# Hybrid decoder block on one core: four more up tiles in wide products, four staging buffers for the first down tiles

### What is the reference?

```python
# D_MODEL = 2048, SEQ = 512, D_FF = 5632
up = rmsnorm(h, g_ffn[layer]) @ w_up[layer]
up = causal_depthwise_conv(up, conv_w[layer], conv_b[layer])     # width 3
gate, val = jnp.split(up, 2, axis=-1)
h = h + (jax.nn.silu(gate) * val) @ w_down[layer]
```

```python
q = rmsnorm(split_heads(sb_q, SB_HEADS), g_q[layer])
k = rmsnorm(split_heads(sb_k, SB_HEADS), g_k[layer])
```

### Which lines change?

`WIDE` goes from 7 to 3, so tiles 3 to 6 use the wide form too. `PAIRED` stays at 7: in tiles 3 to 6 VectorE still forms the sums of weight blocks slot by slot, from tile 7 on for two slots at once. The first sixteen down results go round four staging buffers in place of two; the two new ones lie where the raw product of tiles 6 and 7 will stand, so `product` of these tiles waits until sixteen results have landed. ScalarE's copies of the down results are ordered anew in tiles 2 to 6, the first slot of every wide tile takes its products in the order 0, 2, 3, 4, 5, 6, 1, and in the second head of the first stage ScalarE rounds two units' weights one step earlier, ahead of the inverse roots.

```diff
--- before.py
+++ after.py
@@ -121,7 +121,8 @@
 PRODUCTS = [(A11, B11, 0, 0), (S2, T2, 0, 1), (A12, B21, 1, 0), (S4, B22, 1, 1),
             (A22, T4, 2, 0), (S1, T1, 2, 1), (S3, T3, 3, 0)]
 DVE_STEPS4 = 7
-WIDE = 7
+WIDE = 3
+PAIRED, STAGES_FIRST, FIRST = 7, 4, 16
 WIDE_PRODUCTS = [(A11, B11), (S2, T2), (S3, T3), (A22, T4), (S1, T1), (A12, B21), (S4, B22)]
 EARLY = 3
 
@@ -264,6 +265,7 @@
     y_gate, y_val = sb("y_gate", SEQ, tile[10] + 64), sb("y_val", SEQ, tile[11] + 64)
     stage = [sb(f"stage{j}", SEQ, c0 + 64 + T * j) for j in range(STAGES)]
     assert c0 + 64 + STAGES * T <= c1
+    stage_first = stage + [sb(f"stage_first{j}", SEQ, s_at[6 + j]) for j in range(STAGES_FIRST - STAGES)]
     stage_end = [sb(f"stage_end{j}", SEQ, R2 + T * j) for j in range(END_STAGES)]
     part_sum = sb("part_sum", LAST * SEQ, R2 + T * END_STAGES)
     last_out = sb("last_out", LAST * SEQ, R2 + T * (END_STAGES + LAST))
@@ -347,7 +349,7 @@
     s_raw_ready, s_hi_ready, s_ready = sem("s_raw_ready"), sem("s_hi_ready"), sem("s_ready")
     down_out = sem("down_out")
     added = [sem(f"added{j}") for j in range(STAGES + END_STAGES)]
-    stage_free = sem("stage_free")
+    landed = sem("landed")
     part_sum_in, half_done, last_ready, last_stored = (
         sem("part_sum_in"), sem("half_done"), sem("last_ready"), sem("last_stored"))
     act_step, dve_step = sem("act_step"), sem("dve_step")
@@ -375,7 +377,7 @@
 
     def sums_before(n):
 
-        alone = UPS[min(n, START_F[WIDE])]
+        alone = UPS[min(n, START_F[PAIRED])]
         return alone + (UPS[n] - alone) // 2
 
     def exists(n):
@@ -383,10 +385,14 @@
 
     def stage_of(d):
 
+        if d < FIRST:
+            return stage_first[d % STAGES_FIRST], added[d % STAGES_FIRST], 16 * (d // STAGES_FIRST + 1)
         if d < END:
-            return stage[d % STAGES], added[d % STAGES], 16 * (d // STAGES + 1)
+            j = d % STAGES
+            return stage[j], added[j], 16 * (FIRST // STAGES_FIRST + (d - FIRST) // STAGES + 1)
         j = (d - END) % END_STAGES
-        return stage_end[j], added[STAGES + j], 16 * ((d - END) // END_STAGES + 1)
+        before = FIRST // STAGES_FIRST if j < STAGES_FIRST - STAGES else 0
+        return stage_end[j], added[STAGES + j], 16 * (before + (d - END) // END_STAGES + 1)
 
     def cols_at(t, at_, stride):
 
@@ -660,7 +666,6 @@
                 pool.wait_ge(h_stored[j], 16 * KT // 2)
 
 
-            pool.sem_inc(stage_free, STAGES)
             seen = 0
             for d, c in DOWNS[:-LAST]:
                 buf, done, _ = stage_of(d)
@@ -669,7 +674,7 @@
                 while seen < (d if d < END else d - END_STAGES + 2):
                     _, done, value = stage_of(seen)
                     pool.wait_ge(done, value)
-                    pool.sem_inc(stage_free, 1)
+                    pool.sem_inc(landed, 1)
                     seen += 1
             for d in range(seen, len(DOWNS) - LAST):
                 _, done, value = stage_of(d)
@@ -860,7 +865,11 @@
             def phase1_body(i):
                 for hh in range(HEADS_PER_BODY):
                     for p in range(HEAD_UNITS):
-                        split_ahead(0, i, BODY1, hh * HEAD_UNITS + p)
+                        early = i == 0 and hh == 1
+                        if not (early and p in (3, 5)):
+                            split_ahead(0, i, BODY1, hh * HEAD_UNITS + p)
+                        if early and p in (2, 4):
+                            split_ahead(0, i, BODY1, hh * HEAD_UNITS + p + 1)
                         if not i == hh == 0:
                             head_steps(i, hh - 1, HEAD_UNITS + p)
                         head_steps(i, hh, p)
@@ -1030,10 +1039,13 @@
             def take_down(n, d, slots_done):
 
                 act.wait_ge(slot_done, slots_done)
-                if d < END:
-                    act.wait_ge(stage_free, d + 1)
+                if d < FIRST + STAGES:
+                    if d >= STAGES_FIRST:
+                        act.wait_ge(landed, d - STAGES_FIRST + 1)
+                elif d < END:
+                    act.wait_ge(landed, d - STAGES + 1)
                 elif d >= END + END_STAGES:
-                    act.wait_ge(stage_free, STAGES + d - END_STAGES + 1)
+                    act.wait_ge(landed, d - END_STAGES + 1)
                 act.activation(stage_of(d)[0][:, :], down_bank(d)[:, :], ACT.Copy).then_inc(down_out, 1)
 
             act.sem_inc(down_out, GROUP)
@@ -1048,7 +1060,13 @@
                 slots_done = place(n)[0]
                 if wide(f) and q == KP:
                     low_halves(f, False)
-                if f >= WIDE - 1 and f < FT - 1 and q > KP:
+                if 2 < f < PAIRED and q == 0:
+                    for d in (GROUP * (f - 2) - 2, GROUP * (f - 2) - 1):
+                        take_down(n, d, slots_done)
+                if 2 <= f < 6 and q == KP + 1:
+                    for d in (GROUP * (f - 2), GROUP * (f - 2) + 1):
+                        take_down(n, d, slots_done)
+                if 6 <= f < FT - 1 and q > KP:
                     take_down(n, GROUP * (f - 2) + q - KP - 1, slots_done)
                 if n not in hi_made:
                     hi_slot(n + 3)
@@ -1077,24 +1095,20 @@
                         silu(n, f - 1)
                     if q == 6:
                         s_high(n, f - 1)
-                if 2 < f < WIDE and q in (2, 4):
-                    take_down(n, d0 - 2 + (q == 4), slots_done)
-                if f >= WIDE and q == 2:
+                if f >= PAIRED and q == 2:
                     take_down(n, d0 - 1, slots_done)
                 if 2 <= f < 6:
-                    if q == KP:
-                        p1_copy(n, f)
-                    if q == KP + 1:
-                        conv_term(n, f, 0)
-                        conv_term(n, f, 1)
-                        take_down(n, d0, slots_done)
-                        take_down(n, d0 + 1, slots_done)
-                if 6 <= f < FT - 1:
                     if q == KP:
                         if wide(f):
                             low_halves(f, True)
                         else:
                             p1_copy(n, f)
+                    if q == KP + 1:
+                        conv_term(n, f, 0)
+                        conv_term(n, f, 1)
+                if 6 <= f < FT - 1:
+                    if q == KP:
+                        low_halves(f, True)
                     if q == KP + 2:
                         conv_term(n, f, 0)
                     if q == KP + 3:
@@ -1723,7 +1737,7 @@
 
                 if not exists(n) or not is_up(n) or summed(n):
                     return
-                both = n >= START_F[WIDE]
+                both = n >= START_F[PAIRED]
                 if both and n % 2:
                     return
                 at_, ring, loads = place(n)
@@ -1876,6 +1890,8 @@
                 fn = f
                 dve.wait_ge(silu_ready, fn + 1)
                 dve.wait_ge(dve4_step, fn * DVE_STEPS4 + 7)
+                if f in (6, 7):
+                    dve.wait_ge(landed, FIRST)
                 dve.tensor_tensor(s_raw[f % 8][:, :], y_gate[:, :], y_val[:, :],
                                   ALU.mult).then_inc(s_raw_ready, 1)
 
@@ -2277,7 +2293,7 @@
             def wide_products(at_, f, kp, ring):
 
                 for j0, j1 in ((0, EARLY), (EARLY, 7)) if kp == KP - 1 else ((0, 7),):
-                    for j in range(j0, j1):
+                    for j in (0, 2, 3, 4, 5, 6, 1) if kp == 0 else range(j0, j1):
                         wide_high(f, kp, ring, j)
                     if j0 == 0:
                         pe.wait_ge(w4_ready, at_ + 1)
```

### What does the profiler show before the change?

The page is one execution under the profiler, slowest core; times in us unless marked ns, Lnnn a source line. Parts: engine busy times, 40 slices in busy tenths (PEclk is TensorE's granted clock), DMA queues, the critical chain, the costliest instruction groups (busy, mean ns, idle before and its releaser), DMA issues.

```text
span 2781.9 us, 41114 instructions
## 1 busy us (share of the span) xinstructions
PE 2775.1 (100%) x14858; PEld 2403.7 (86%) x14858; DVE 2109.6 (76%) x3543; ACT 1285.3 (46%) x1738; POOL 428.2 (15%) x579
## 2 busy tenths in 40 slices
PE   9999999999999999999999999999999999999999
PEld 7888888888889999888889988888888888888887
DVE  7776777677777878444468988888888888888884
ACT  5444434443433334333345555555555555555554
POOL 2022154324400000000000110111101011110102
PEclk9999999999999999999999999999999999999999
DMA  5464586676534555444455666556556666655657
GB/s 181 144 178 96 176 189 137 176 192 125 112 118 153 168 177 176 143 143 143 137 168 145 149 141 138 139 136 144 135 138 140 138 139 135 144 136 137 140 138 163
DMA packets 187446, 410.97 MB, mean 148 GB/s; under 512 B 22288, under 2 KB 50320, under 8 KB 186128
## 3 DMA queue, kind: packets, MB, share of 16 engines
q1 hardware_dynamic: 120240, 283.90, 33.0%
q0 software_dynamic: 67040, 124.82, 23.8%
HBM read 347.81 MB, written 112.72 MB: 166 GB/s over the span
## 4 chain that ended last, share of the span: by engine, by line
PE 97%; DVE 2%; ACT 1%; issue 0%; DMA 0%; SPq 0%; DVEq 0%; ACTq 0%
PE bank L2268 17%; PE bank L1995 12%; PE bank L1997 12%; PE bank L1996 12%; PE bank L2274 9%; PE bank L2359 6%; PE bank L2360 6%; PE bank L2363 6%; PE bank L2221 3%; PE bank L2222 3%; PE bank L2223 3%; PE bank L2324 2%; PE bank L2326 2%; PE bank L2325 2%; PE bank L2069 1%; PE bank L2103 1%
## 5 line engine op out<-in xcount | busy, mean ns | idle before, releaser
L965 ACT ACTIVATE w_hi<-w_two 128x896 fp32r<-128x896 f32 (+1 forms) x528 | 434.3, 839 | 358.3 <-DVE w_two L1748 311.9
L2268 PE MATMUL bank<-v_parts,w_hi 128*128 128x512 f32 x2072 | 531.0, 392 | 0.0
L1755 DVE TENSOR_TENSOR w_lo<-w_two,w_hi 128x896 fp32r<-128x896 f32 (+1 forms) x528 | 495.9, 952 | 25.4 <-ACT w_hi L965 24.6
L2268 PEld LDWEIGHTS bank<-v_parts,w_hi 128*128 128x128 f32 x2072 | 370.2, 189 | 63.5
L1995 PE MATMUL bank<-u_hi,w_hi 128*128 128x512 f32 x1000 | 395.4, 395 | 0.2 <-DVE w_lo L1129 0.2
L1997 PE MATMUL bank<-u_hi,w_lo 128*128 128x512 f32 x1000 | 389.9, 390 | 0.0
L1996 PE MATMUL bank<-u_lo,w_hi 128*128 128x512 f32 x1000 | 389.3, 389 | 0.0
L1129 DVE TENSOR_TENSOR w_lo<-w_raw,w_hi 128x1024 fp32r<-128x1024 f32 x189 | 230.4, 1222 | 133.4 <-ACT w_hi L686 131.3
L668 POOL DMA_DIRECT2D out_t<-stage x168 | 142.6, 851 | 1161.9 <-ACT stage L1037 1129.5
L2274 PEld LDWEIGHTS bank<-v_parts,w_lo 128*128 128x128 f32 x2072 | 292.4, 190 | 26.3
L2274 PE MATMUL bank<-v_parts,w_lo 128*128 128x256 f32 x2072 | 300.5, 282 | 0.0
(11 more groups left out here) (303 smaller groups left out, 5266.5 us busy)
## 6 DMA issues: line engine op xcount, KB each, us to landing
w_two<-wslots SPq DMA_DIRECT2D x504, 256.0 KB, 2.7
w_raw<-wstream SPq DMA_DIRECT2D x189, 512.0 KB, 3.5
out_t<-stage POOLq DMA_DIRECT2D x168, 256.0 KB, 4.3
sums_scratch<-wfirst POOLq DMA_DIRECT2D x72, 448.0 KB, 5.6
g_raw<-sums_scratch SPq DMA_DIRECT2D x48, 448.0 KB, 3.3
g_raw<-wgates SPq DMA_DIRECT2D x48, 256.0 KB, 2.9
w_two<-sums_scratch SPq DMA_DIRECT2D x24, 448.0 KB, 3.3
sums_scratch<-sums_scratch POOLq DMA_DIRECT2D x72, 128.0 KB, 4.5
```

The costliest lines, as they stand in the source:

```text
L965: act.activation(w4_hi[ring][:, 0:width], w4_raw[ring][:, 0:width], ACT.Copy).then_inc(w4_hi_ready, 1)
L1755: dve.tensor_tensor(w4_lo[ring][:, 0:width], w4_raw[ring][:, 0:width], w4_hi[ring][:, 0:width].bitcast(F32), ALU.subtract).then_inc(w4_rea ...
L2268: nc.tensor.matmul(bank[j].rearrange("p (a c) -> p a c", a=2), w4_hi[ring][:, w * P:(w + 1) * P], both, start=kp == 0, stop=False, skip_gr ...
```

### How long did it take before?

| | before |
|---|---|
| time, median of 3 | 2783.75 us (2783.39 to 2783.79) |
| the profiled execution's own time | 2783.4 us |
| its span in the profile | 2781.9 us |
| TensorE (PE) busy | 2775.1 us, 100% |
| weight loads (PEld) busy | 2403.7 us, 86% |
| VectorE (DVE) busy | 2109.6 us, 76% |
| ScalarE (ACT) busy | 1285.3 us, 46% |
| GpSimd (POOL) busy | 428.2 us, 15% |
| granted clock, whole span | 1.00 |

### What happened to the run time?

New time over old: 1.0068, so slower.

| | before | changed |
|---|---|---|
| time, median of 6 | 2783.71 us | 2802.78 us |
| lowest to highest | 2783.25 to 2783.79 | 2801.55 to 2803.72 |
| ratio | | 1.0068, 95% interval 1.0059 to 1.0078 |
| the profiled execution's own time | 2783.4 us | 2801.63 us |
| its span | 2781.9 us | 2800.1 us |

A forecast was written before the change was run, and what follows sets the result against it. The prediction took TensorE to bound the kernel and summed -2.4 us (wide form), -0.2 us (second head) and +4.7 us (new waits) to +2.1 us, giving 2785.8 us, range 2781.2 to 2790.5 us.

The forecast's parts named there:

- 2.4 us gained by the wide form: Up slots of four changed tiles: eight wide slots take 19.55 us against 20.15 us narrow, 4 x 0.60 = 2.4 us saved.
- 0.2 us gained in the second head: Second head: rounding weights earlier gives at most a few tenths, since TensorE hardly waits there; 0.2 us in the sum.
- 4.7 us of new waits: Tiles 4 to 6: TensorE waits 4 to 5 us for remainders and down banks as VectorE lags; 4.7 us in the sum.
- That TensorE bounds the kernel: Whole kernel: TensorE is busy 2775.1 of 2781.9 us, so only fewer matmuls or a new wait move the end.
- about 27 us of work per tile: Newly wide tiles: additions of halves, 2.0 us per tile, bring VectorE to about 27.0 us where TensorE needs 25.0.
- a wide slot to ask for its remainder 1.6 us later than a narrow one: Up slots: this later request and VectorE's lead make up for some 2 us of its 3 x 2.0 us lag at most.
- some for down banks that ScalarE, itself waiting for VectorE's sums, empties late: Tiles 4 to 6: an unsized part of the 4 to 5 us of TensorE waits, the others being for remainders.
- The strongest rival that the prediction named: ScalarE and VectorE wait in order at early and late halves; TensorE loses 2.5 us in four tiles, 2791 us; slower: 0.16.

### Why was the prediction wrong?

The main cause of the 19.1 us is the order of ScalarE's work at the end of each newly wide tile. A narrow tile gathers its products in banks 0 to 3 and leaves its down results in banks 4 to 7, so the next narrow tile does not meet them. A wide tile's seven products need banks 0 to 6 at once, and with wide tiles the third down result lies in bank 1, which the next tile's first slot needs. The changed kernel lets ScalarE copy it only behind a rounding and two conv starts that wait for VectorE: TensorE stood for 10.6 us in the first slots of the four tiles (in tile 3, which follows a narrow tile, for bank 6), and the granted clock fell behind three of these stops. With only those copies moved ahead of the conv starts the kernel took 2787.7 us in place of 2802.8 us; with only the four tiles put back to the narrow form it took 2781.4 us, late copies and all.

The prediction was 2785.8 us, from 2.4 us gained by the wide form, 0.2 us gained in the second head and 4.7 us of new waits. Point by point:

- That TensorE bounds the kernel and that the wide form saves 0.6 us per tile, 2.4 us in all, was right: with the copies moved, up slots took 19.55 to 19.67 us against 20.15 us. The Trainium skill, "TensorE: Matmul & The Clock Gate", section "Back-to-back issue gap", gives N/2.4 + 2.5 ns as the gap of an isolated matmul of N columns; seven of 512 and seven of 256 in place of 21 of 256 would save only 0.14 us per tile by it (an estimate: 8 x 7 x 2.5 ns). The trace decides: 256 columns came every 0.120 us and the saving is 0.6 us.
- That the second head's earlier rounding gives a few tenths was wrong. It gave 1.9 us (2781.4 us with it alone, 2783.4 us without). The step took TensorE's waits of the moment in which the weights are rounded and overlooked a wait of 1.1 us further on, at the scores, for a k that came late from VectorE. VectorE had stood twice for 2.31 us, until ScalarE, behind the inverse roots, had rounded the weights; with the rounding early both waits are gone, and VectorE makes k at 139.1 us in place of 142.4 us.
- That VectorE would have about 27 us of work per tile where TensorE needs 25.0 us was near. With the copies moved, and without TensorE's wait at the start of a tile for the additions by which VectorE takes up the tile before, tile 4 with the down slots ahead of tile 5 took 28.3 us; VectorE was busy for 26.2 us of it and waited 1.4 us for ScalarE's copies of low halves. Removing that wait of TensorE gained nothing (2787.5 against 2787.7 us). The price set on this surplus, 4.7 us, was too low: the kernel with the copies moved lies 6.2 us above the one with the early rounding alone, and with the 2.4 us of the faster products added it loses 8.6 us, nearly twice as much. The prediction also took a wide slot to ask for its remainder 1.6 us later than a narrow one; a wide slot asks 1.59 us after its start and a narrow one 0.23 us after its own, so the difference is 1.4 us.
- The step that failed is the sum of TensorE's waits, forecast at 4 to 5 us for tiles 4 to 6 and put into the sum as 4.7 us. It was worked out from VectorE's rate and put ScalarE's part down as "some for down banks that ScalarE, itself waiting for VectorE's sums, empties late". ScalarE's order was never followed through with the bank numbers: the new waits came to 14.8 us (13.4 us in tiles 4 to 6), and those for down copies were 10.6 us of it. The order could be read in the diff: the loop over d at the first slot of the next tile comes after both conv starts.
- The clock was not in the sum at all. Behind a wait of 1.4 us and one of 3.1 us, with 1.65 us of matmuls between, the granted clock was 0.50 for five microseconds, 1.2 GHz of 2.4, and seven products took 3.19 us in place of 1.78 us. Over the three tiles about 5.7 us went that way, by what remains of the up slots once waits, restarts and the saving are taken out. The stretches of five microseconds behind the stops say the same: clocks of 0.50 and 0.84, 0.89 and 0.77, and 0.70, each taken with TensorE's busy time there (4.24, 5.00, 1.92, 5.00 and 4.81 us), make 5.7 us. The same page of the Trainium skill, section "A second HAM failure mode: psum-queue depth-cycling", tells of a kernel that cycles through PSUM banks and whose clock swings between its two levels, as TensorE idles briefly between groups of matmuls; the trace agrees in that a clock of 0.50 stands behind stops for a bank.
- With what was measured the sum closes: 1.8 us gained ahead of the tiles, 2.4 us by the wide form, against 14.8 us of waits, 2.0 us of restarts behind the seven of them (0.28 us each) and 5.7 us of clock, give 18.3 us more; the two spans differ by 18.2 us.
- The strongest rival that the prediction named, 2791 us, was the right kind of event (ScalarE and VectorE waiting for each other in order), with less than half the loss per tile: 2.5 us were supposed, and tiles 4 to 6 lost 5.8 to 7.2 us each against the narrow form, with the wait for VectorE's additions included.

What remains open: how much of the 5.7 us of clock would go with a single one of the two waits taken away; how the 8.6 us divide between VectorE's work and its waits for ScalarE's copies; and whether pairing VectorE's sums in these tiles pays if its first pair is loaded in time. None of these was tried.

### What carries over to other kernels?

When a change makes one stage use more buffers of a shared pool, list for every buffer who frees it, and read that engine's program order from the freeing instruction back: what stands before it and waits for a third engine is the price. A sum of rates per engine finds how fast the stage can go, and misses such a wait, which here was 10.6 us of 14.8 us. On an engine that is never idle, price a stop above its own length by what the clock does behind a stop of that size in a trace: here 1.4 us alone left it at 1.00, and 2.2 us did not.

### What was new of the hardware?

The granted clock reacts to short stops. In the kernel with copies moved, single stops of 1.4 us, and of 0.6 us and 0.4 us before them in the same down slots, left it at 1.00. One single stop of 2.2 us (with the sums paired) already had 0.66 over the five microseconds behind it, and the two down slots behind it took 7.15 us in place of 5.47 us. The changed kernel's 1.4 and 3.1 us, 1.65 us of matmuls between them, had 0.50, then 0.84. Each stop also costs a little more than its idle time: the down stretch with a wait of 1.39 us was 1.67 us longer than the one without.
